# Neighbourhood attention: job pieces ahead of the values, turns behind other pieces, and VectorE's bias factor one unit ahead of its copies

## The chip, the cores and the metric

The kernel runs on the eight cores of one Trainium2 chip, one batch element on each core, with the same program and no exchange between the cores. The metric is the device time of the slowest core in microseconds (us), as a median over runs.

## The reference, cut to what matters

```python
x = x + 0.5 * swiglu(rmsnorm(x, ffn1_norm[l]), ...)
h = rmsnorm(x, mix_norm[l]); proj = h @ w_in[l]
y_na   = neighbourhood_attention(na_q, na_k, na_v, na_rpb[l]) @ w_br_na[l]    # 8 heads of 64, window 8 x 16, bias rpb
y_diff = ...; y_mem = ...                                                      # two more mixers
x = x + (g0 * y_na + g1 * y_diff + g2 * y_mem) @ w_out[l]                      # sigmoid gates g
x = x + 0.5 * swiglu(rmsnorm(x, ffn2_norm[l]), ...); return rmsnorm(x, final_norm)
```

The change touches the neighbourhood attention alone. A query at (row, column) of a 32 x 64 grid sees 8 x 16 keys around it. In the kernel the softmax is exp(score) times a table that holds exp(bias), zero outside the window; numerator and denominator come from one matmul against the values with a column of ones.

## The kernel before, in words

The stages follow each other: first feed-forward, memory attention and its merge, neighbourhood attention and its merge, differential attention and its merge, output projection, second feed-forward, final norm.

The neighbourhood stage goes over four pairs of heads (`hp`), each with four groups of four query tiles, each in five chunks of keys: 4 x 4 x 5 = 80 units `U`. The engines share the work of a unit, each in its own program order:

- TensorE (`pe_na`): in iteration U it issues `scores(U + 2)` (L934, into one of two PSUM pairs), then `values(U)` (L952, which waits until the bias factor of U is done), then the job pieces that a planner put into unit U.
- ScalarE (`act_na`): exp of the scores (L993), `exp(U)`. Query jobs that ended in unit W are copied out of PSUM (`queries`, L983) behind `exp(W + 2)`. Bias tables are made between (L979).
- VectorE (`dve_na`): `factor(U)` multiplies exp(U) by its table (L1027, one instruction of 1024 columns or two that make up 1024 together, fewer at chunk 4 of the first and last group). At the first unit of a group `normalised` (L1036, L1040) divides the finished sums of the group before, into `naO`. `copied` moves key jobs (L1009), value jobs (L1012) and turns (L1016) out of PSUM.

A job projects 512 tokens of q, k or v for the next groups or the next pair of heads, in 8 k-steps that the planner (`na_plan`) spreads over the units, about four to a unit and more at a group's last unit. A turn `T` transposes one group's output with four matmuls (L909). A value job's steps are L915, those of query and key jobs L919. Successive jobs alternate between two PSUM banks, so job J can't start before job J - 2 has been copied out:

```python
if k0 == 0:
    if J >= 2:
        need(J - 2)
```

A turn takes a bank in this series like any other job, and is put in as soon as no job is half done at or after the first unit of the next group. The planner's order has jobs ending at such a place, then the turn, then the next job, in twelve units: U = 5, 15, 36, 41 and 55, where a key or value job has ended in the same unit and another job follows the turn at once; U = 20, 25 and 46, where the same holds and the other job follows in the next unit; and U = 10, 31, 60 and 65, where the ended job is a query job, which ScalarE copies.

In VectorE's loop before, unit U runs `factor(U)`, then `normalised` at a group's first unit, then `copied` for the jobs whose last piece was in unit U - 1.

Of the kernel before, what the change touches and what calls it, by code (L numbers as in the profile page):

```python
# [142 lines left out]
def build_nc():  # L143
# [51 lines left out]
    def bkb(i):  # L195
        return bk(i).bitcast(BF16)
# [76 lines left out]
    with contextlib.ExitStack() as es:  # L273
# [541 lines left out]
        NU = 20  # L815
        na_jobs, na_index, na_turn, na_unit = [], {}, {}, {}

        def na_plan():

            queue, at, plan, left = na_job_list(), [NA_BEFORE, 0], [], 0.0  # L820
            for J in range(NA_BEFORE):
                na_jobs.append(queue[J])
            turns = []
            for U in range(4 * NU):
                pieces = []
                left += NA_PACE + (3.4 if U % 5 == 4 else -0.85)
                if U % 5 == 0 and U:
                    turns.append(U // 5 - 1)
                while True:
                    if at[1] == 0 and turns:  # L830
                        na_unit[len(na_jobs)] = U
                        pieces.append((len(na_jobs), 0, 4))
                        na_jobs.append(("T", turns[0] // 4, turns.pop(0)))
                        continue
                    if left < 1 or at[0] == len(queue) or (at[1] == 0 and queue[at[0]][1] > U // NU + 1):
                        break
                    if at[1] == 0:
                        na_jobs.append(queue[at[0]])
                    n = min(int(left), KD - at[1])
                    J = len(na_jobs) - 1  # L840
                    pieces.append((J, at[1], at[1] + n))
                    left -= n
                    at[1] += n
                    if at[1] == KD:
                        na_unit[J] = U
                        at = [at[0] + 1, 0]
                plan.append(pieces)
            assert at[0] == len(queue) and not turns
            na_jobs.append(("T", 3, 15))
            for J, job in enumerate(na_jobs):  # L850
                na_index[job] = J
            return plan

        na_pieces = na_plan()
# [8 lines left out]
        def na_done(J):  # L863
            return J + 1
# [22 lines left out]
        def pe_na(e):  # L887
            seen = {"a_qf": 0, "a_free": 0}

            def need(J):  # L890
                name, count = na_freed(J)
                if seen[name] < count:
                    e.wait_ge(sm[name], count)
                    seen[name] = count

            def job(J, k0, k1):
                kind, hp, n = na_jobs[J]
                bank = bk(na_bank[J])
# [3 lines that stand above are left out]
                    elif J == 1:  # L902
                        e.wait_ge(sm["g_y"], 30)
                    if kind == "q" and n == 0:
                        e.wait_ge(sm[f"wsl{hp % 2}"], wsl_due[4 + hp])
                if kind == "T":
                    e.wait_ge(sm["a_on"], 2 * n + 2)
                    for j in range(4):
                        ins = e.transpose(out=bkb(na_bank[J])[:, j * 128:(j + 1) * 128], in_=naO[n % 2][:, j, :],  # L909
                                          identity=identb[:])  # L910
                elif kind == "v":
                    for i in range(4 * k0, 4 * k1):
                        tt, k = i // KD, i % KD
                        t = 4 * n + tt
                        ins = e.matmul(bank[:, tt * 128:(tt + 1) * 128], lhsT=hT[:, k, t * 128:(t + 1) * 128],  # L915
                                       rhs=naw[hp % 2][2][:, k, :], start=(k == 0), stop=(k == KD - 1))
                else:
                    for k in range(k0, k1):
                        ins = e.matmul(bank, lhsT=naw[hp % 2][0 if kind == "q" else 1][:, k, :],  # L919
                                       rhs=hT[:, k, n * 512:(n + 1) * 512], start=(k == 0), stop=(k == KD - 1))  # L920
                if kind == "T" or k1 == KD:
                    ins.then_inc(sm["a_job"], 1)

            def scores(U):
                hp, g, c = U // NU, U % NU // 5, U % 5
                need(na_index["q", hp, g])
                if U >= 2:
                    e.wait_ge(sm["a_exp"], U - 1)
                o = 0
                for kt, t0, n, _ in chunks[g][c]:  # L930
                    need(na_index["k", hp, kt // 4])
                    for h in range(2):
                        r = slice(64 * h, 64 * h + 64)
                        ins = e.matmul(pairs[U % 2][:, 512 * h + 128 * o:512 * h + 128 * (o + n)],  # L934
                                       lhsT=nak[hp % 2][r, kt * 128:(kt + 1) * 128],
                                       rhs=naq[hp % 2][r, t0 * 128:(t0 + n) * 128], start=True, stop=True)
                    o += n
                ins.then_inc(sm["a_s"], 1)

            def values(U):  # L940
                hp, g, c = U // NU, U % NU // 5, U % 5
                e.wait_ge(sm["a_f"], U + 1)
                if c == 0 and U:
                    e.wait_ge(sm["a_on"], 2 * (U // 5))
                o = 0
                for kt, t0, n, _ in chunks[g][c]:
                    need(na_index["v", hp, kt // 4])
                    for t in range(t0, t0 + n):
                        for h in range(2):
                            first = c == 0 and h == 0 and t % 2 == 0  # L950
                            final = c == 4
                            ins = e.matmul(bk(t % 4 // 2)[:, (t % 2) * 130 + h * 65:(t % 2) * 130 + h * 65 + 65],  # L952
                                           lhsT=naE[U % 4][:, h, 128 * (o + t - t0):128 * (o + t - t0) + 128],
                                           rhs=nav[hp % 2][:, kt, h, :], start=first, stop=final, skip_group_check=True)
                    o += n
                ins.then_inc(sm["a_pv"], 1)

            for J in range(3):
                job(J, 0, KD)
            e.wait_ge(sm["g_sig"], 32)  # L960
            scores(0)
            scores(1)
            for J in range(3, NA_BEFORE):
                job(J, 0, KD)
            for U in range(4 * NU):
                if U + 2 < 4 * NU:
                    scores(U + 2)
                values(U)
                for J, k0, k1 in na_pieces[U]:
                    job(J, k0, k1)  # L970
            last = len(na_jobs) - 1
            pe_merge(e, 1, lambda: job(last, 0, KD), "a_free", na_freed(last)[1])
# [31 lines left out]
        def dve_na(e):  # L1004
            def copied(J):
                kind, hp, n = na_jobs[J]
                bank = bk(na_bank[J])
                if kind == "k":
                    e.tensor_copy(out=nak[hp % 2][:, n * 512:(n + 1) * 512], in_=bank  # L1009
                                  )._wait_ge(sm["a_job"], na_done(J)).then_inc(sm["a_free"], 1)  # L1010
                elif kind == "v":
                    e.tensor_copy(out=nav[hp % 2][:, 4 * n:4 * n + 4, :, 0:64],  # L1012
                                  in_=bank.rearrange("p (t h c) -> p t h c", t=4, h=2)
                                  )._wait_ge(sm["a_job"], na_done(J)).then_inc(sm["a_free"], 1)
                elif kind == "T":
                    e.tensor_copy(out=oT[:, hp, (n % 4) * 512:(n % 4 + 1) * 512], in_=bkb(na_bank[J])[:, 0:512]  # L1016
                                  )._wait_ge(sm["a_job"], na_done(J)).then_inc(sm["a_free"], 1)
# [29 lines left out]
            e.wait_ge(sm["a_one"], 2)  # L1047
            for J in range(NA_BEFORE - 1):
                copied(J)
            for U in range(4 * NU):  # L1050
                factor(U)
                if U == 0:
                    copied(NA_BEFORE - 1)
                if U % 5 == 0 and U:
                    normalised(U // 5 - 1)
                for J, W in na_unit.items():
                    if W + 1 == U:
                        copied(J)
# [505 lines left out]
```

## Time and profile before

| what | value |
|---|---|
| time, median of 3 runs | 1839.29 us (1838.84 to 1840.04) |
| profiled execution: time | 1838.65 us |
| profiled execution: span of the slowest core (core 0) | 1837.1 us |
| spans of the eight cores | 1832.3 to 1837.1 us |
| TensorE busy, all stages | 1786.2 us, 97% |
| VectorE, ScalarE busy | 794.4 us (43%), 716.4 us (39%) |
| mean granted TensorE clock | 0.995 to 0.997 |

The neighbourhood units run from 655 to 797 us of the span. The profile gives, for each group of instructions, the idle time of its engine just before it and what ended that idle time.

### The profile page before, as it was taken

To read this page: it belongs to the slowest core of one execution; us is meant where nothing else is said; L and a number is where in the kernel's file an instruction comes from. 1 tells how busy PE (TensorE), PEld (TensorE's weight loads), DVE (VectorE), ACT (ScalarE), POOL (GpSimd) and SP (SyncE) were. 2 spreads that over 40 slices of the span, in tenths; PEclk is the share of its full clock that TensorE was granted. 3 is DMA by queue.
4 is the path that set the end of the run, shared out by engine and by line. 5 is a ranking of instruction groups with operands and counts; after the bars stand their busy time and mean duration, and the time that the engine had idled before them with its cause. 6 is when DMAs were issued, how large, how long until landed. Compare 5 with 4: busy or idle time off the path is not lost.

```text
span 1837.1 us, 29117 instructions; the slowest of 8 cores (1832.3 to 1837.1 us)
## 1 busy us (share of the span) xinstructions
PE 1786.2 (97%) x11814; PEld 927.3 (50%) x11814; DVE 794.4 (43%) x1321; ACT 716.4 (39%) x998; POOL 137.4 (7%) x164
## 2 busy tenths in 40 slices
PE   7999999999999999999999999999999999999997
PEld 4444444444554455544577777654454444444443
DVE  3243332422743256655444544545552333314228
ACT  5610111021843266642387887852461101110125
POOL 1010000000011110025000000002100100000000
PEclk9999999999999999999999999999999999999999
DMA  9570413413042333055010101016620704134004
GB/s 176 141 92 1 56 25 46 58 23 35 12 53 24 46 36 53 2 52 49 9 19 2 19 2 19 2 11 85 72 41 7 92 0 52 29 47 58 1 1 184
DMA packets 128720, 79.53 MB, mean 43 GB/s; under 512 B 68880, under 2 KB 116400, under 8 KB 128592
## 3 DMA queue, kind: packets, MB, share of 16 engines
q0 software_dynamic: 123184, 59.03, 26.6%
q1 hardware_dynamic: 5408, 18.64, 3.1%
q8 instruction: 99, 1.62, 0.4%
q14 instruction: 29, 0.24, 0.0%
HBM read 128.28 MB, written 8.39 MB: 74 GB/s over the span
## 4 chain that ended last, share of the span: by engine, by line
PE 91%; ACT 4%; DVE 2%; DMA 1%; issue 1%; POOL 0%; DVEq 0%; SPq 0%; ACTq 0%; POOLq 0%
PE P L494 17%; PE B L440 16%; PE P L770 9%; PE P L456 8%; PE B L456 8%; PE B L1197 5%; PE B L781 4%; PE P L1181 4%; PE B L919 3%; PE P L1401 2%; ACT R L1274 2%; PE B L915 2%; PE B L1132 2%; PE B L655 2%; PE B L952 1%; PE B L1141 1%
## 5 line engine op out<-in xcount | busy, mean ns | idle before, releaser
L507 ACT ACTIVATE R<-B 128x512 f32<-128x512 f32 x176 | 105.0, 597 | 699.0 <-PE B L440 698.9
L440 PE MATMUL B<-hT,R 128*128 128x512 bf16 x1408 | 332.3, 379 | 2.5 <-DMA R<-ffn_w_gate 1.6
L494 PE MATMUL P<-R 128*128 128x512 bf16 x1408 | 313.0, 379 | 1.1 <-DVE xs L547 0.3
L1274 ACT ACTIVATE R<-P 128x1024 bf16<-128x1024 f32 x256 | 253.5, 1023 | 74.6 <-PE P L1181 38.1
L547 DVE SCALAR_TENSOR_TENSOR xs<-P,xs 128x512 f32<-128x512 f32 x256 | 176.8, 691 | 112.9 <-PE P L494 112.2
L440 PEld LDWEIGHTS B<-hT,R 128*128 128x128 bf16 x1408 | 137.1, 98 | 167.7 <-issue 4.4
L494 PEld LDWEIGHTS P<-R 128*128 128x128 bf16 x1408 | 132.1, 97 | 175.5 <-issue 28.9
L770 PE MATMUL P<-hT,R 128*128 128x512 bf16 x768 | 182.5, 382 | 0.0
L531 DVE TENSOR_TENSOR R<-B,R 128x512 bf16<-128x512 f32 x88 | 60.8, 691 | 245.4 <-PE B L456 238.0
L456 PE MATMUL B<-hT,R 128*128 128x512 bf16 x704 | 166.3, 379 | 0.1
L456 PE MATMUL P<-hT,R 128*128 128x512 bf16 x704 | 166.3, 379 | 0.0
L531 DVE TENSOR_TENSOR R<-P,R 128x512 bf16<-128x512 f32 x88 | 60.8, 691 | 236.4 <-PE P L456 224.3
L1197 PEld LDWEIGHTS B<-R 128*128 128x128 bf16 x2048 | 134.4, 98 | 52.1 <-DVE R L1308 1.6
L1197 PE MATMUL B<-R 128*128 128x129 bf16 x2048 | 158.9, 220 | 1.0 <-DVE R L1308 0.6
L799 ACT ACTIVATE R<-P,par 128x512 f32<-128x512 f32 x96 | 65.8, 687 | 184.1 <-DVE R L807 176.4
L807 DVE TENSOR_TENSOR R<-B,R 128x512 f32<-128x512 f32 (+1 forms) x96 | 66.3, 691 | 129.2 <-PE B L781 129.2
L770 PEld LDWEIGHTS P<-hT,R 128*128 128x128 bf16 x768 | 75.6, 99 | 91.7 <-issue 3.2
L1181 PE MATMUL P<-R 128*128 128x512 bf16 x384 | 114.1, 379 | 0.9 <-ACT R L1274 0.9
L456 PEld LDWEIGHTS B<-hT,R 128*128 128x128 bf16 x704 | 68.8, 98 | 83.4 <-issue 0.6
L456 PEld LDWEIGHTS P<-hT,R 128*128 128x128 bf16 x704 | 68.8, 98 | 82.6
L781 PE MATMUL B<-R 128*128 128x512 bf16 x384 | 98.4, 381 | 2.2 <-DVE R L1333 0.8
L993 ACT ACTIVATE R<-P 128x1024 bf16<-128x1024 f32 (+1 forms) x80 | 77.8, 980 | 46.1 <-PE P L934 46.1
(165 smaller groups left out, 1696.7 us busy)
## 6 DMA issues: line engine op xcount, KB each, us to landing
R<-ffn_w_gate POOLq DMA_DIRECT2D x22, 512.0 KB, 8.9
R<-ffn_w_up POOLq DMA_DIRECT2D x22, 512.0 KB, 11.5
R<-ffn_w_down POOLq DMA_DIRECT2D x6, 1536.0 KB, 19.1
y<-R SPq DMA_DIRECT2D x16, 512.0 KB, 2.6
R<-w_in POOLq DMA_DIRECT2D x28, 256.0 KB, 6.7
xs<-x SPq DMA_DIRECT2D x12, 512.0 KB, 7.6
R<-w_gate POOLq DMA_DIRECT2D x24, 256.0 KB, 4.5
R<-nab POOLq DMA_DIRECT2D x4, 768.0 KB, 7.3
```

The lines of the kernel that those rows point to most:

```text
L440: ins = e.matmul(bk(u % 2), lhsT=wgs[s][sl][:, k, cc * 128:(cc + 1) * 128], rhs=hT[:, k, n * 512:(n + 1) * 512], start=(k == 0), stop=(k = ...
L456: ins = e.matmul(bk(2 + u % 2), lhsT=wus[s][sl][:, k, cc * 128:(cc + 1) * 128], rhs=hT[:, k, n * 512:(n + 1) * 512], start=(k == 0), stop= ...
L494: ins = e.matmul(bk(4 + d % 2), lhsT=actT[:, c, t * 128:(t + 1) * 128], rhs=wds[gi % 2][:, c, j * 512:(j + 1) * 512], start=(c == 0), stop ...
L507: e.activation(out=sgs[u % 2], in_=bk(u % 2), func=AF.Silu)._wait_ge(sm[f"f{s}_gate"], u + 1).then_inc(sm[f"f{s}_silu"], 1)
L531: e.tensor_tensor(out=actT[:, cl, n * 512:(n + 1) * 512], in0=bk(2 + u % 2), in1=sgs[u % 2], op=ALU.mult)._wait_ge(sm[f"f{s}_up"], u + 1). ...
L547: e.scalar_tensor_tensor(out=xt, in0=bk(4 + d % 2), scalar=0.5, in1=xt, op0=ALU.mult, op1=ALU.add)._wait_ge(sm[f"f{s}_down"], d + 1).then_ ...
L770: ins = e.matmul(bk(3 + i % 3), lhsT=wgts[b][sl][:, k, :], rhs=hT[:, k, n * 512:(n + 1) * 512], start=(k == 0), stop=(k == KD - 1))
L781: ins = e.matmul(bk(i % 3), lhsT=wbrs[b][sl][:, k, :], rhs=oT[:, k, n * 512:(n + 1) * 512], start=(k == 0), stop=(k == 3))
L993: e.activation(out=naE[U % 4][:, :, 0:w], in_=pairs[U % 2][:, :].rearrange("p (h n) -> p h n", h=2)[:, :, 0:w], func=AF.Exp)._wait_ge(sm[" ...
L1181: ins = e.matmul(ps, lhsT=kk, rhs=ql if kt // 4 < n else qr, start=True, stop=True)
L1197: ins = e.matmul(banks[a // 3][:, (a % 3) * 129:(a % 3) * 129 + 129], lhsT=dE[U % 3][:, m * 512 + j * 128:m * 512 + j * 128 + 128], rhs=dv ...
L1274: e.activation(out=dE[U % 3], in_=pairs[U % 2][:, :], func=AF.Exp, bias=-SLOPES[blk // 4] * 512.0 * abs(kt // 4 - blk % 4))._wait_ge(sm["d ...
```

## The change

There are three edits. The planner puts a turn at a group's first unit behind at least one other piece, where there is one to be had. TensorE issues, at a group's first unit, the pieces that stand ahead of the turn before `values(U)` and no longer behind it. VectorE runs `factor` one unit ahead: `factor(0)` ahead of the loop, then in unit U first `normalised`, then `factor(U + 1)`, then the copies of the jobs that ended in unit U - 1.

```diff
@@ na_plan
-                    if at[1] == 0 and turns:
+                    if at[1] == 0 and turns and (pieces or U % 5 or left < 1 or at[0] == len(queue)):
@@ pe_na
                 if U + 2 < 4 * NU:
                     scores(U + 2)
+                ahead = 0
+                if U % 5 == 0:
+                    while ahead < len(na_pieces[U]) and na_jobs[na_pieces[U][ahead][0]][0] != "T":
+                        ahead += 1
+                for J, k0, k1 in na_pieces[U][:ahead]:
+                    job(J, k0, k1)
                 values(U)
-                for J, k0, k1 in na_pieces[U]:
+                for J, k0, k1 in na_pieces[U][ahead:]:
                     job(J, k0, k1)
@@ dve_na
             for J in range(NA_BEFORE - 1):
                 copied(J)
+            factor(0)
             for U in range(4 * NU):
-                factor(U)
+                if U % 5 == 0 and U:
+                    normalised(U // 5 - 1)
+                if U + 1 < 4 * NU:
+                    factor(U + 1)
                 if U == 0:
                     copied(NA_BEFORE - 1)
-                if U % 5 == 0 and U:
-                    normalised(U // 5 - 1)
                 for J, W in na_unit.items():
                     if W + 1 == U:
                         copied(J)
```

Followed through, the planner's edit changes one place of its list: at U = 50 the turn stood ahead of the first four steps of the query job `q30` (pair 3, tokens 0 to 511), and goes to U = 51, behind that job's last step. All other pieces keep their units and their order in the list. With the second edit, the pieces ahead of the turn at 15 of the 16 first units (all but U = 75, which has only a turn) are issued ahead of `values(U)`.

## Rows read from the trace of the kernel before

**Rows 1.** The page's first part: busy time, share and instructions of each engine.

```profile
PE 1786.2 (97%) x11814; PEld 927.3 (50%) x11814; DVE 794.4 (43%) x1321; ACT 716.4 (39%) x998; POOL 137.4 (7%) x164
```

**Rows 2.** Groups by line, 655 to 796 us: busy, mean, idle before and releasers.

```profile
L919 PE MATMUL B<-hT,R 128*128 128x512 bf16 x230 | 58.7, 378 | 3.2 <-ACT R L983 3.2
...
L952 PE MATMUL B<-R 128*128 128x65 bf16 x603 | 32.5, 195 | 2.9 <-DVE R L1027 1.9 <-DVE R L1040 1.0
L915 PE MATMUL B<-R,hT 128*128 128x128 bf16 x448 | 31.1, 219 | 3.3 <-DVE R L1009 2.0 <-DVE R L1012 1.3
```

**Rows 3.** Timeline of unit 5: start, length, engine, instruction, idle before.

```profile
665.95 0.39 PE L934 MATMUL P<-R 64*128 64x384 bf16 x4
...
666.27 0.42 PE L952 MATMUL B<-R 128*128 128x65 bf16 x8
666.38 1.02 ACT L993 ACTIVATE R<-P 128x1024 bf16<-128x1024 f32 x1 [0.77 <-PE P L934]
...
666.53 0.38 PE L919 MATMUL B<-hT,R 128*128 128x512 bf16 x1
...
666.75 0.39 PE L909 MATMUL B<-identb,R 128*128 128x128 bf16 x4
666.95 0.69 DVE L1009 CAST R<-B 128x512 bf16<-128x512 f32 x1 [0.98 <-PE B L919]
667.55 0.41 DVE L1016 COPY R<-B 128x512 bf16<-128x512 bf16 x1
...
667.78 0.83 PE L915 MATMUL B<-R,hT 128*128 128x128 bf16 x12 [0.65 <-DVE R L1009]
667.89 0.75 DVE L1027 TENSOR_TENSOR R<-R 128x768 bf16<-128x768 bf16 x2
```

**Rows 4.** ScalarE's timeline: exp(17), (22), (27), (38), (43), (48), (57).

```profile
685.30 1.02 ACT L993 ACTIVATE R<-P 128x1024 bf16<-128x1024 f32 x1 [1.42 <-PE P L934]
...
694.76 1.02 ACT L993 ACTIVATE R<-P 128x1024 bf16<-128x1024 f32 x1 [0.81 <-PE P L934]
...
703.30 1.02 ACT L993 ACTIVATE R<-P 128x1024 bf16<-128x1024 f32 x1 [0.60 <-PE P L934]
...
723.30 1.02 ACT L993 ACTIVATE R<-P 128x1024 bf16<-128x1024 f32 x1 [0.55 <-PE P L934]
...
732.53 1.02 ACT L993 ACTIVATE R<-P 128x1024 bf16<-128x1024 f32 x1 [0.30 <-PE P L934]
...
741.96 1.02 ACT L993 ACTIVATE R<-P 128x1024 bf16<-128x1024 f32 x1 [0.52 <-PE P L934]
...
757.92 1.02 ACT L993 ACTIVATE R<-P 128x1024 bf16<-128x1024 f32 x1 [0.71 <-PE P L934]
```

**Rows 5.** TensorE's timeline: the job behind each turn, units 15, 21, 26, 36, 41, 47, 55.

```profile
687.16 0.38 PE L915 MATMUL B<-R,hT 128*128 128x128 bf16 x4 [0.66 <-DVE R L1012]
...
696.59 1.05 PE L915 MATMUL B<-R,hT 128*128 128x128 bf16 x16
...
705.34 0.83 PE L915 MATMUL B<-R,hT 128*128 128x128 bf16 x12
...
724.93 0.61 PE L915 MATMUL B<-R,hT 128*128 128x128 bf16 x8 [0.65 <-DVE R L1012]
...
734.36 0.38 PE L915 MATMUL B<-R,hT 128*128 128x128 bf16 x4 [0.65 <-DVE R L1009]
...
743.80 1.05 PE L915 MATMUL B<-R,hT 128*128 128x128 bf16 x16
...
759.40 0.83 PE L915 MATMUL B<-R,hT 128*128 128x128 bf16 x12 [0.70 <-DVE R L1009]
```

**Rows 6.** Timeline: exp(53) on ScalarE, first piece of job k30 (unit 52) on TensorE.

```profile
751.31 1.02 ACT L993 ACTIVATE R<-P 128x1024 bf16<-128x1024 f32 x1
...
752.80 0.81 PE L919 MATMUL B<-hT,R 128*128 128x512 bf16 x3
```

**Rows 7.** Stretch 795 to 799 us: busy by engine, then granted clock, DMA share, GB/s.

```profile
795.00:799.00 4.00, 3.30 (x19) 1.65 (x20) 1.86 (x7) 1.46 (x2) 0.00 (x0) 0.57 0.36 35
```

## The prediction

> **What bounds the kernel now.** I read the page first. TensorE is busy for 97% of the span [rows 1], so what the change can win or lose is time in which TensorE stands still. Next come the groups by line of the neighbourhood units, from 655 to 796 us, to see how much of that there is and who ends it. It is little. TensorE waits 3.3 us for VectorE's copies ahead of value jobs, 3.2 us for ScalarE's query copies ahead of key jobs, and 2.9 us ahead of the values, of which 1.9 us for the factor and 1.0 us for the normalised output [rows 2]. That is 9.4 us in all. The 3.3 us of the first wait fall in five units (5, 15, 36, 41, 55), about 0.65 us in each [rows 3, 5].
>
> The timeline of one such place shows the mechanism. In unit 5 TensorE issues the scores of unit 7 at 665.95, the values of unit 5 at 666.27, the last step of key job k03 at 666.53 and the turn at 666.75. Then it stands for 0.65 us and begins the next value job at 667.78. VectorE was idle and waiting for that key job: it starts the copy at 666.95, within the last matmul's modelled length, and takes 0.69 us. The matmul follows 0.14 us after the copy's end (666.95 + 0.69 = 667.64). Only after the copies, at 667.89, does VectorE multiply the exp of unit 7 by its bias, although that exp was finished at 666.38 + 1.02 = 667.40 [rows 3]. The reader should keep the two paths apart. A copy out of the bank hangs on the job that has just ended, and a factor hangs on scores, exp and the factor before it. Before the change the copy stood ahead of factor(7) in VectorE's queue.
>
> **VectorE's edit.** The copies of jobs that ended in unit W used to stand behind factor(W + 1). Now they stand behind factor(W + 2). Factor(W + 2) needs exp(W + 2), and the scores for it are issued by TensorE only at the top of iteration W, the very iteration in which the job ends. So a wait is added, and behind the waiting factor stands the copy that TensorE needs for its next job. Its length runs as follows.
>
> - The end of the exp to the start of a factor is a handoff from one engine to another. The nearest row is the one from the copy to the matmul, 0.14 us [rows 3], and I take that. The bounds are 0 and three times that value.
> - A whole factor lasts as long as a copy of 0.69, and the next instruction starts 0.60 after the copy's start (666.95 to 667.55) [rows 3]. I use 0.60. A factor in two parts spans 0.75 [rows 3], less the same overlap of 0.08 gives 0.67.
> - The copy takes 0.69, and 0.14 passes to the matmul.
>
> So TensorE can go on at the exp's end + 1.57 (whole: 0.14 + 0.60 + 0.69 + 0.14) or + 1.64 (two parts). Unit 5: 667.40 + 1.64 = 669.04 against 667.78, so +1.26 us [rows 3]. For the other seven the exp's end is its start + 1.02 [rows 4], and TensorE's present start is in [rows 5]:
>
> - unit 15, whole: 686.32 + 1.57 = 687.89 against 687.16, +0.73
> - unit 20: 695.78 + 1.57 = 697.35 against 696.59, +0.76
> - unit 25, two parts: 704.32 + 1.64 = 705.96 against 705.34, +0.62
> - unit 36, two parts: 724.32 + 1.64 = 725.96 against 724.93, +1.03
> - unit 41, two parts: 733.55 + 1.64 = 735.19 against 734.36, +0.83
> - unit 46, two parts: 742.98 + 1.64 = 744.62 against 743.80, +0.82
> - unit 55, whole: 758.94 + 1.57 = 760.51 against 759.40, +1.11
>
> The sum is 7.16 us. Three of these (20, 25, 46) have no marked wait today. There the copy is just covered by the next unit's scores and values, and that cover is too short for the longer path.
>
> The page "VectorE: DVE Perf Modes" of the Trainium skill, section "The DRAIN you can't avoid", says that an operation starts only when the one before has left the pipeline. Read against recorded ends, this would lengthen each of the eight paths by 0.08 to 0.09 us and the sum by about 0.7 us. The trace does not agree in that form: recorded starts are 0.60 us apart under a length of 0.69 [rows 3].
>
> The edit gives nothing back in the same stretch. Factors are not late except at the tail, where units have no job pieces. There the values wait 1.9 us for factors [rows 2], but each factor then waits for its exp, and an exp of 1.02 us a unit [rows 4] is longer than scores and values together (665.95 to 666.53, 0.58 us [rows 3]). ScalarE paces that tail, so an earlier place in VectorE's queue is worth nothing there, or at best the few tenths by which turn copies stand in its way. I take 0 and bound the gain at 0.7 us. The order of normalised against the factors around it stays as it was, so its 1.0 us stays.
>
> In units without a turn the delayed copy is hidden by the other bank's job. From the scores' start the new path needs 0.43 (665.95 to 666.38) + 1.02 + 1.57 = 3.02 us [rows 3]. The closest place is the job that ends in unit 28. From the top of that iteration to the next user of its bank there are two scores and values (0.58 us each, below) and, by the planner's list, four and five steps of 0.22 us (666.53 to 666.75 [rows 3]): 3.14 us, a margin of 0.1. Units 33 and 38 come next with ten steps, 3.36 us. If handoffs took 0.3 us more than I assume, unit 28 would cost 0.2 us, and the eight places 0.3 us each, 2.4 us.
>
> **TensorE's edit.** Moving the tail of a job ahead of the values ends that job 0.26 us earlier (values: 666.27 to 666.53 [rows 3]) and puts 0.26 us of work between it and its successor. By itself that would take 0.26 us off the waits of units 5, 15 and 55, 0.8 us. With VectorE's edit it takes off nothing, since the copy is then held by the exp, whose scores are issued ahead of both. For the same reason it does nothing for units 10, 60 and 65: ScalarE copies a query job behind exp(W + 2), and that exp's scores don't move. Unit 31 isn't moved at all, since it isn't a group's first. The four keep their 3.2 us [rows 2]. The instructions are the same ones and cost nothing more. No transfer is issued from them; GpSimd's weight loads wait for jobs that end within 0.3 us of their present place, many units ahead of need.
>
> **The planner's edit.** One turn goes from unit 50 to unit 51. The bank series shifts by one, so key job k30 in unit 52 now waits for query job q30, which ScalarE copies behind exp(53), and no longer for a turn. That exp ends at 751.31 + 1.02 = 752.33. A copy as long as VectorE's, 0.69, and 0.14 give 753.16 against a start of 752.80 [rows 6]: +0.36 at most, 0 at least. I take 0.2, as consecutive instructions overlap by about 0.1.
>
> **Sum.** 7.2 + 0.2 = 7.4 us. The profiled execution took 1838.65 us for a span of 1837.1 us and lies 0.64 us under the median. It goes to about 1846.0 us and the median to 1839.3 + 7.4 = 1846.7 us. All of it should reach the end, as TensorE is busy 97% of the span and the waits that follow are for engines that take their work from TensorE and shift with it.
>
> **Rivals.**
>
> 1. The clock falls as well. TensorE would now stand 0.65 + 1.26 = 1.9 us in unit 5, and nearly 1.8 us in unit 55. Behind the tail of this stage, which has its waits close together, the granted clock of 795 to 799 us is 0.57 [rows 7]: about 3.4 us at the lower level (1.2 GHz), where work takes twice as long, so 1.7 us lost in a fall. One to three such falls give 1848.4 to 1851.8 us. Against it: the jobs around the new waits are dense, while the stretch before the fall was sparse. The page "TensorE: Matmul & The Clock Gate", section "HAM oscillation — how this bites in real kernels", says that waits between matmuls can throttle the array; rows 7 agree that a fall happens in this kernel. Chance 0.12.
> 2. Part of the delay is hidden. VectorE's handoff from the exp is faster or the exps come earlier than in the rows, and the three units without a marked wait stay covered: 7.2 less 0.76 + 0.62 + 0.82 leaves 5.0, and 0.2 off each of the other five 4.0. Time 1843.3 to 1844.5 us. The rows speak against it, since exp(22), (27) and (48) each followed an idle ScalarE and can't come earlier. Chance 0.09.
> 3. Not slower. The factor costs the copy nothing, because its exp has ended before the job does, and only the 0.26 us of cover stay: 3 x 0.26 = 0.8 us gained, 0.7 us more at the tail, 1838 to 1839 us. It decides at the point where the exp ends 0.74 us (handoff and factor) or more before the job's last matmul. In unit 5 it ends 0.87 us after that matmul's start (667.40 against 666.53), so it misses by over a microsecond [rows 3]. Chance 0.07.
>
> The forecast itself has 0.72.
>
> **How the numbers follow.** A measurement of this kernel can tell about 0.2%, 3.7 us, from no change. The forecast's own range is 7.4 less 2 (0.7 gained at the tail, handoffs shorter by 0.14 at eight places, 0.2 for the planner) to plus 2.4 (longer handoffs), 1844.7 to 1849.1. Taking in the nearer halves of rivals 1 and 2, the range is 1843.8 to 1850.5. Slower by over 0.2%: forecast, rival 1 and half of rival 2, 0.88. Within: 0.10. Faster: 0.02.
>
> **What would show it.** In the trace after, the idle time ahead of L915 goes from 3.3 us to about 10 us. L1009 and L1012 start right behind an L1027 at all eight places, TensorE stands 1.9 us in unit 5, the wait for L983 stays at 3.2 to 3.5 us, and the stretch from 655 us to the merge's first gate is 7 us longer. If the copies start ahead of the factor's end, or if TensorE's wait in unit 5 is under 1 us, the main step is wrong. If the stage grows by 7 us and the whole by clearly more, look at the clock.

## The result and the profile after

The changed kernel takes 1849.61 us (median of 6 runs, 1848.72 to 1850.36), against 1839.53 us for the kernel before on the same chips. The ratio is 1.0056, with a 95% interval of 1.0044 to 1.0068: slower by 10.3 us (8.1 to 12.5). In some executions of every kernel the cores of one die or of both are granted a lower clock and the time is longer; all times here are medians of the other executions alone. The forecast was +7.4 us and 1846.7 us. The time lies inside the stated range of 1843.8 to 1850.5 us, but 0.5 us above the forecast's own range, in the band of 1848.4 to 1851.8 us that the prediction gave to its first rival, the clock.

The groups by line of the changed kernel, 655 to 806 us, against [rows 2]. L1015 and L1018 are now the copies of keys and values, L989 that of queries, L1033 the factor, L999 the exp.

```profile
L1033 DVE TENSOR_TENSOR R<-R 128x1024 bf16<-128x1024 bf16 (+3 forms) x112 | 54.9, 516 | 59.8 <-ACT R L999 59.6
L919 PE MATMUL B<-hT,R 128*128 128x512 bf16 x212 | 54.5, 379 | 4.6 <-ACT R L989 4.0
L952 PE MATMUL B<-R 128*128 128x65 bf16 x600 | 33.4, 199 | 2.3 <-DVE R L1033 1.3 <-DVE R L1046 1.0
L915 PE MATMUL B<-R,hT 128*128 128x128 bf16 x448 | 33.2, 227 | 9.8 <-DVE R L1015 6.8 <-DVE R L1018 3.0
```

TensorE's wait for VectorE's copies went from 3.3 to 9.8 us, 6.5 us more. This trace lacks some matmul records (212 of L919 against 230 [rows 2]), so I count the added time between starts below and not in idle time. Unit 5 in the same trace, against [rows 3]:

```profile
665.74 0.39 PE L934 MATMUL P<-R 64*128 64x384 bf16 x4
...
666.07 0.39 PE L919 MATMUL B<-hT,R 128*128 128x512 bf16 x1
...
666.18 1.02 ACT L999 ACTIVATE R<-P 128x1024 bf16<-128x1024 f32 x1 [0.77 <-PE P L934]
666.29 0.41 PE L952 MATMUL B<-R 128*128 128x65 bf16 x8
...
666.54 0.38 PE L909 MATMUL B<-identb,R 128*128 128x128 bf16 x4
667.30 0.76 DVE L1033 TENSOR_TENSOR R<-R 128x768 bf16<-128x768 bf16 x2 [1.54 <-ACT R L999]
667.98 0.68 DVE L1015 CAST R<-B 128x512 bf16<-128x512 f32 x1
668.58 0.41 DVE L1022 COPY R<-B 128x512 bf16<-128x512 bf16 x1
...
668.81 0.83 PE L915 MATMUL B<-R,hT 128*128 128x128 bf16 x12 [1.88 <-DVE R L1015]
```

The key job's last step is at 666.07, ahead of the values as the change has it. VectorE stands idle for 1.54 us with that job finished in front of it, because the factor of unit 7 is next in its queue and the exp ends only at 667.20. The factor starts 0.10 us after the exp's end, the copy 0.68 us after the factor, and the next job 0.15 us after the copy's end. From scores to next job it is 3.07 us, where it was 1.83 us [rows 3].

The other starts behind a turn on TensorE, against [rows 5], in the order of units 15, 21, 26, 36, 41, 47, 52 and 55:

```profile
690.38 0.38 PE L915 MATMUL B<-R,hT 128*128 128x128 bf16 x4 [1.36 <-DVE R L1018]
...
700.55 1.05 PE L915 MATMUL B<-R,hT 128*128 128x128 bf16 x16 [0.71 <-DVE R L1015]
...
709.89 0.83 PE L915 MATMUL B<-R,hT 128*128 128x128 bf16 x12 [0.56 <-DVE R L1015]
...
730.47 0.61 PE L915 MATMUL B<-R,hT 128*128 128x128 bf16 x8 [1.66 <-DVE R L1018]
...
740.70 0.38 PE L915 MATMUL B<-R,hT 128*128 128x128 bf16 x4 [1.45 <-DVE R L1015]
...
750.94 1.05 PE L915 MATMUL B<-R,hT 128*128 128x128 bf16 x16 [0.77 <-DVE R L1015]
...
760.32 0.59 PE L919 MATMUL B<-hT,R 128*128 128x512 bf16 x2 [0.36 <-ACT R L989]
...
767.78 0.83 PE L915 MATMUL B<-R,hT 128*128 128x128 bf16 x12 [1.46 <-DVE R L1015]
```

Counted from the scores of unit W + 2 to the next job in either trace, units 5, 15, 20, 25, 36, 41, 46 and 55 take 1.24, 0.71, 0.74, 0.59, 1.00, 0.79, 0.80 and 1.08 us more, 6.95 us in all. The row at 760.32 is one to read with care. It shows two steps where [rows 6] show three, and the scores behind it start at 760.84: the first step, 0.22 us, has no record, and its absence lengthens the marked wait (on core 7, where all three steps have records, TensorE stands for 0.14 us, too short to be marked). From the scores of unit 52 (755.90; 748.77 before) to those of unit 55 (760.84; 753.54 before) the changed kernel takes 4.94 us against 4.77: unit 52 costs 0.17 us. So the waits add 7.1 us. The rise of L919's wait from 3.2 to 4.0 us comes from such gaps too; on core 7 it is 3.2 us in both kernels. Some expectations below were written with 0.4 us for unit 52 and 7.3 us for the sum, before I had seen this.

What is left is the clock, whose granted level falls from 2.4 to 1.2 GHz for a while; I call this a fall. Busy time, granted clock and DMA of the changed kernel in two stretches of 10 us, behind the waits of units 5 and 55:

```profile
core 0: us, PE busy (x) PEld busy (x) DVE busy (x) ACT busy (x) POOL busy (x), PEclk, DMA share, GB/s
665.00:675.00 10.00, 8.06 (x91) 5.29 (x91) 4.57 (x11) 4.08 (x5) 0.00 (x0) 0.83 0.01 2
765.00:775.00 10.00, 8.34 (x111) 6.49 (x110) 4.46 (x10) 3.81 (x5) 0.00 (x0) 0.83 0.01 2
```

A mean of 0.83 is 3.4 of 10 us at 1.2 GHz instead of 2.4. Seven of the eight cores have one or two such falls between 655 and 785 us, ten in all; before the change none had one there. Nine of the ten come with the waits of units 5 (four cores) and 55 (five cores): they begin between 0.1 us ahead of the end of the wait and 1.3 us behind it. The tenth is on core 6, in unit 36, at 728.96 us. There TensorE stood twice:

```profile
725.80 0.39 PE L934 MATMUL P<-R 64*128 64x384 bf16 x4
727.50 0.41 PE L952 MATMUL B<-R 128*128 128x65 bf16 x8 [1.31 <-issue]
...
729.23 1.01 PE L915 MATMUL B<-R,hT 128*128 128x128 bf16 x8 [0.66 <-DVE R L1018]
```

The first wait, 1.31 us ahead of the values, is one for which the profile shows no releaser, and no other core has it. The other seven cores stand once in unit 36, 1.66 us for the copy, and have no fall there. I took the length of the stage from each core's timeline, from the first scores to the merge's first gate:

| kernel | stage, mean of 8 cores | lowest and highest | falls between 655 and 785 us |
|---|---|---|---|
| before | 146.2 us | 146.1, 146.3 | none |
| changed | 155.6 us | 153.9, 157.0 | 10 on 7 cores |

From that gate to the first gate of the last merge the mean core takes 420.6 us against 419.8 us; six cores have a fall of 6.8 us about 800 us, across the end of the stage, where three cores had one of 3.4 us before. So the mean core loses 9.4 us in the stage and 0.8 us behind it, 10.2 us, close to the 10.3 us measured for the slowest core. The cores of the changed kernel also show what a fall costs. With all the waits and no fall the stage takes 153.2 us (the experiment with idle matmuls, below). Core 7, with one fall and none at the end, takes 154.6 us, core 5, with two, 156.2 us, and core 2, with only the one at the end, 153.9 us. That is 1.4 to 1.5 us for a fall among the units and 0.7 us for what the one at the end takes from the stage. Ten falls and six of those ends, spread over eight cores, are about 1.8 and 0.5 us, which with 7.0 us of waits make 9.3 of the 9.4 us.

### The profile page after: what moved, and what is told of

It reads as the page before. It is cut to its first block, busy times and chain, and to the rows that moved or that the text cites. A ratio compares the mean times of both kernels' runs of the same rounds, so it can differ in the third digit from the quotient of the medians.

```text
span 1848.2 us, 28911 instructions; the slowest of 8 cores (1841.4 to 1848.2 us)
## 1 busy us (share of the span) xinstructions
PE 1778.0 (96%) x11608; PEld 931.5 (50%) x11814; DVE 794.5 (43%) x1321; ACT 716.4 (39%) x998; POOL 136.6 (7%) x164
## 4 chain that ended last, share of the span: by engine, by line
PE 90%; ACT 4%; DVE 2%; issue 2%; DMA 1%; DVEq 0%; POOL 0%; SPq 0%; ACTq 0%; POOLq 0%
PE P L494 17%; PE B L440 16%; PE P L770 9%; PE P L456 8%; PE B L456 8%; PE B L1205 5%; PE B L781 4%; PE P L1189 4%; PE B L919 2%; PE P L1409 2%; ACT R L1282 2%; PE B L915 2%; PE B L1140 2%; PE B L655 1%; PE B L1149 1%
## 5 line engine op out<-in xcount | busy, mean ns | idle before, releaser
L494 PE MATMUL P<-R 128*128 128x512 bf16 x1379 | 310.5, 379 | 2.9 <-DVE xs L547 0.5
L1189 PE MATMUL P<-R 128*128 128x512 bf16 x349 | 106.6, 379 | 3.3 <-ACT R L1282 1.1
L999 ACT ACTIVATE R<-P 128x1024 bf16<-128x1024 f32 (+1 forms) x80 | 78.0, 982 | 56.5 <-PE P L934 56.4
```

Source lines behind the costliest of these rows:

```text
L494: ins = e.matmul(bk(4 + d % 2), lhsT=actT[:, c, t * 128:(t + 1) * 128], rhs=wds[gi % 2][:, c, j * 512:(j + 1) * 512], start=(c == 0), stop ...
L999: e.activation(out=naE[U % 4][:, :, 0:w], in_=pairs[U % 2][:, :].rearrange("p (h n) -> p h n", h=2)[:, :, 0:w], func=AF.Exp)._wait_ge(sm[" ...
L1189: ins = e.matmul(ps, lhsT=kk, rhs=ql if kt // 4 < n else qr, start=True, stop=True)
```

## The experiments

All are timed against the kernel before, on the same chip; "+9.6 us" and the like are worked out from the ratio. The theory: the loss is the wait for copies that stand behind factor(W + 2), 7.1 us with unit 52, and the rest is what the clock loses through those waits. The rivals: the order of the pieces on TensorE is needed for the loss; running the factor ahead costs in all units; the rest is another wait.

**VectorE's edit alone.** The kernel before with this:

```diff
+            factor(0)
             for U in range(4 * NU):
-                factor(U)
-                if U == 0:
-                    copied(NA_BEFORE - 1)
                 if U % 5 == 0 and U:
                     normalised(U // 5 - 1)
+                if U + 1 < 4 * NU:
+                    factor(U + 1)
+                if U == 0:
+                    copied(NA_BEFORE - 1)
```

Expected: 

> The kernel before with VectorE's edit alone (factor ahead of the copies). Theory: the whole loss comes from the copies behind factor(W + 2) at eight places, about 7 us, plus what the clock takes where TensorE then stands still. The starts behind the turns are 3.0 to 3.07 us after the scores of unit W + 2, as in the changed kernel, whatever the order of values and pieces. So 1846.5 to 1850 us, 7 to 10.5 us over the kernel before. Rival: the loss needs the order of the pieces as well (values ahead of the turn), then this one stays under +3.7 us.

Measured: 1848.3 us, ratio 1.0052 (1.0039 to 1.0065), +9.6 us. Its timeline of unit 5, on its slowest core:

```profile
665.54 0.39 PE L934 MATMUL P<-R 64*128 64x384 bf16 x4
665.87 0.42 PE L952 MATMUL B<-R 128*128 128x65 bf16 x8
666.12 0.38 PE L919 MATMUL B<-hT,R 128*128 128x512 bf16 x1
666.34 0.39 PE L909 MATMUL B<-identb,R 128*128 128x128 bf16 x4
668.61 0.90 PE L915 MATMUL B<-R,hT 128*128 128x128 bf16 x12 [1.89 <-DVE R L1009]
```

The values stand ahead of the key job again, and the next job still comes 3.07 us after the scores. At the other seven places it comes 3.00 to 3.07 us after them, as in the changed kernel. The edit is sufficient for the loss, and the rival is out. On the two cores without a fall inside the units the stage takes 153.0 and 153.2 us, 7 us more than before.

**The planner's and TensorE's edits alone.** The changed kernel with VectorE's loop of before, the reverse of the diff above.

Expected: 

> The changed kernel with VectorE's loop of before: the planner's and TensorE's edits alone. Theory: 0.26 us off the waits of units 5, 15 and 55, and 0.2 to 0.4 us more at unit 52, so -0.6 to -0.2 us, which timing can't tell from the kernel before (1838.9 to 1839.3 us). The wait ahead of L915 goes from 3.3 to about 2.5 us. Rival (the order of the pieces is what costs): +3 us or more.

Measured: 1838.4 us, ratio 0.9997 (0.9987 to 1.0006). The order of pieces costs nothing that can be measured. The group of the value jobs, 653 to 796 us, shows the three shorter waits:

```profile
L915 PE MATMUL B<-R,hT 128*128 128x128 bf16 x467 | 32.4, 219 | 2.6 <-DVE R L1015 1.5 <-DVE R L1018 1.1
```

In its unit 5 the wait is 0.41 us, where it was 0.65 us [rows 3]: the 0.26 us of cover are real where no exp holds the copy.

**Copies first at eight places.** The changed kernel with this:

```diff
+            first = [5, 15, 20, 25, 36, 41, 46, 55]
...
-                if U + 1 < 4 * NU:
+                if U + 1 < 4 * NU and U - 1 not in first:
                     factor(U + 1)
...
                     if W + 1 == U:
                         copied(J)
+                if U - 1 in first:
+                    factor(U + 1)
```

Expected: 

> The changed kernel with the copies ahead of factor(W + 2) at the eight places only (W = 5, 15, 20, 25, 36, 41, 46, 55), and behind it in all other units. Theory: the loss is made at these eight places alone, so 1838.5 to 1839.5 us, as the kernel before. Rival: running the factor ahead costs in other units too (late bank, ScalarE's queue), then 1 to 3 us of the loss stay.

Measured: 1838.0 us, ratio 0.9995 (0.9985 to 1.0005). The group of the value jobs, 655 to 796 us, stands at 2.2 us of waits, where the changed kernel has 9.8:

```profile
L915 PE MATMUL B<-R,hT 128*128 128x128 bf16 x448 | 31.2, 219 | 2.2 <-DVE R L1018 1.1 <-DVE R L1015 1.1
```

Eight of VectorE's orders carry the whole loss, and the factor ahead in the other units costs nothing that can be measured.

**Idle matmuls in the waits.** The changed kernel, with TensorE at work behind the turn:

```diff
+            fill = {5: 7, 15: 5, 20: 2, 25: 2, 36: 6, 41: 5, 46: 2, 55: 5}
+            def filler(U):
+                e.wait_ge(sm["a_exp"], U + 2)
+                for _ in range(fill[U]):
+                    e.matmul(pairs[(U + 3) % 2][:, 0:512], lhsT=identb[:], rhs=hT[:, 0, 0:512], start=True, stop=True)
...
                     job(J, k0, k1)
+                    if na_jobs[J][0] == "T" and U in fill:
+                        filler(U)
```

Expected: 

> The changed kernel with idle matmuls behind the turn at the eight places (7, 5, 2, 2, 6, 5, 2 and 5 of 128x512, 0.22 us each, into a PSUM pair whose exp is done), so that TensorE is at work while it waits for the copy. They leave the result as it is, and end before the copy does. Theory that the part beyond 7.3 us is the clock: the falls of the clock inside the neighbourhood units, 3.4 us each behind the waits of units 5 and 55, are gone, and the time is 1846 to 1847.5 us, 2 to 3 us under the changed kernel. Rival (the extra is another wait): as the changed kernel, 1849 to 1850 us.

Measured: 1845.59 us, ratio 1.0038 (1.0025 to 1.0051), +7.0 us, against +10.3 us for the changed kernel, and 0.4 us under the expected range. The two intervals overlap a little, so the traces have to decide. Unit 5 on its slowest core, and the granted clock of core 0 over the units:

```profile
665.47 0.39 PE L941 MATMUL P<-R 64*128 64x384 bf16 x4
...
666.49 1.67 PE L929 MATMUL P<-hT,identb 128*128 128x512 bf16 x7
668.54 0.66 PE L915 MATMUL B<-R,hT 128*128 128x128 bf16 x9 [0.37 <-DVE R L1024]
```

```profile
core 0: us, PE busy (x) PEld busy (x) DVE busy (x) ACT busy (x) POOL busy (x), PEclk, DMA share, GB/s
655.00:785.00 130.00, 122.08 (x1384) 69.69 (x1403) 76.39 (x183) 80.47 (x98) 6.70 (x8) 1.00 0.21 26
```

The next job still comes 3.07 us after the scores, so the copies' delay is untouched. What has changed is that TensorE works through it, and no core has a fall between 655 and 785 us. Five cores have none at the end of the units either, and their stage takes 153.2 to 153.4 us against 146.2 before. That is the bare delay, 7.0 us, beside 7.1 us counted from the starts. The 155.6 us of the changed kernel's mean core are 2.4 us more. The mean over all eight cores is 153.4 us here, and 419.7 us behind the stage against 420.6: 3.1 us less than in the changed kernel together, about the 3.3 us between the two ratios.

**Which waits bring the clock down.** Two kernels split the eight places into parts that cost nearly the same by waits alone. Both are the changed kernel with the copies behind the factor only at the units in `late`:

```diff
+            late = [5, 36, 55]               # and, in the other kernel, [15, 20, 25, 41, 46]
...
-                if U + 1 < 4 * NU:
+                if U + 1 < 4 * NU and U - 1 in late:
                     factor(U + 1)
...
                         copied(J)
+                if U + 1 < 4 * NU and U - 1 not in late:
+                    factor(U + 1)
```

The three longest, expected: 

> The changed kernel with the copies behind factor(W + 2) only at W = 5, 36 and 55 (the three longest new waits, 1.9, 1.7 and 1.5 us) and ahead of it elsewhere. By the starts in the changed kernel's trace the copies cost 1.24 + 1.00 + 1.08 = 3.3 us, the planner's shift adds 0.4 and unit 15 gives 0.3 back: +3.4 us over the kernel before by waits alone. Theory that long waits bring the clock's falls: falls inside the units as in the changed kernel, 1.5 to 2.5 us more, so +5 to +6 us, 1844.5 to 1845.5 us. Rival (the falls come from the sum of all waits, or at no particular wait): +3.4 to +4.5 us, and about as much as the companion run with the other five.

The five others, expected: 

> The same with the copies behind the factor only at W = 15, 20, 25, 41 and 46 (waits of 0.6 to 1.5 us). Costs by the starts in the trace: 0.71 + 0.74 + 0.59 + 0.79 + 0.80 = 3.6 us, the planner's shift 0.4, less 0.5 that units 5 and 55 give back: +3.5 us by waits alone. Theory: no fall of the clock between 655 and 785 us, so +3 to +4 us, 1842.5 to 1843.5 us. Rival: as much as the run with the three longest, falls included.

Measured: ratio 1.0023 (1.0013 to 1.0034), +4.2 us, for the three, and 1.0018 (1.0008 to 1.0028), +3.3 us, for the five. The difference in time is too small for these intervals, and the first is under the 5 to 6 us that I expected. The clock tells them apart. The stretch 655 to 785 us on core 4, first with the three, then with the five:

```profile
655.00:785.00 130.00, 120.51 (x1371) 69.72 (x1368) 77.62 (x185) 80.24 (x98) 6.69 (x8) 0.97 0.21 26
```

```profile
655.00:785.00 130.00, 120.29 (x1401) 68.82 (x1399) 78.10 (x188) 82.39 (x100) 6.69 (x8) 1.00 0.22 26
```

With the three longest all eight cores have a fall in this stretch (seven of them behind the wait of unit 55, three behind that of unit 5, none behind that of unit 36) and a mean stage of 151.2 us. With the five others no core has one, and the mean stage is 149.7 us. So the falls don't come with the sum of the waits, but with single places, units 5 and 55. The length of the wait alone doesn't pick them out either. TensorE stands 1.66 us in unit 36 in the changed kernel, in the one with VectorE's edit alone and in this one, on 23 cores with no fall behind it. In the first two of these it stands as long in unit 55 (0.20 + 1.46 and 0.47 + 1.19 us), and 11 of 16 cores have a fall there.

**A version that takes the waits away.** The kernel before, VectorE's loop unchanged, with the tail of the ended job ahead of the scores, and ScalarE's copy of the four query jobs ahead of exp(W + 2):

```diff
             for U in range(4 * NU):
+                ahead = 0
+                if any(na_jobs[J][0] == "T" for J, _, _ in na_pieces[U]):
+                    while na_jobs[na_pieces[U][ahead][0]][0] != "T":
+                        ahead += 1
+                for J, k0, k1 in na_pieces[U][:ahead]:
+                    job(J, k0, k1)
                 if U + 2 < 4 * NU:
                     scores(U + 2)
                 values(U)
-                for J, k0, k1 in na_pieces[U]:
+                for J, k0, k1 in na_pieces[U][ahead:]:
                     job(J, k0, k1)
...
+            early = [J for J in na_unit if na_jobs[J][0] == "q" and na_jobs[J + 1][0] == "T" and na_unit[J + 1] == na_unit[J]]
             for U in range(4 * NU):
+                for J in early:
+                    if na_unit[J] + 2 == U:
+                        queries(J)
```

Expected: 

> A version of the kernel before that takes the waits behind turns away: in every unit with a turn TensorE issues the ended job's last pieces ahead of scores(U + 2), and scores, values and the turn (0.9 us) then cover the copy of 0.69 us + 0.14 us; the four query jobs ahead of a turn are copied by ScalarE ahead of exp(W + 2), not behind it. VectorE's loop is that of before. Theory: the 6.5 us of waits for L1009, L1012 and L983 shrink to under 1 us, so 1833 to 1834.5 us. Rival: scores issued 0.2 to 0.7 us later make exp and factor late and the values wait instead, then over 1837 us.

Measured: 1834.8 us, ratio 0.9967 (0.9955 to 0.9980), faster by 6.1 us than the kernel before (1840.5 us on this chip), and 0.9% under the changed one (1.0056 / 0.9967 = 1.0089). Its groups by line, 655 to 792 us, and its unit 5:

```profile
L919 PE MATMUL B<-hT,R 128*128 128x512 bf16 x231 | 57.1, 378 | 0.0
...
L952 PE MATMUL B<-R 128*128 128x65 bf16 x608 | 33.2, 197 | 2.5 <-DVE R L1037 1.3 <-DVE R L1050 1.1
L915 PE MATMUL B<-R,hT 128*128 128x128 bf16 x448 | 31.0, 219 | 1.7 <-issue 0.9 <-DVE R L1019 0.7
```

```profile
666.48 0.39 PE L934 MATMUL P<-R 64*128 64x384 bf16 x4
666.58 0.69 DVE L1019 CAST R<-B 128x512 bf16<-128x512 f32 x1 [0.30 <-PE B L919]
...
666.80 0.42 PE L952 MATMUL B<-R 128*128 128x65 bf16 x8
...
667.06 0.38 PE L909 MATMUL B<-identb,R 128*128 128x128 bf16 x4
...
667.42 0.83 PE L915 MATMUL B<-R,hT 128*128 128x128 bf16 x12
```

The waits of 3.3 and 3.2 us for copies [rows 2] are gone but for 0.7 us; for the 0.9 us marked "issue" the profile shows no releaser, and five cores have no such wait. In unit 5 the copy runs under scores, values and turn, and the next job follows the turn with no marked wait. The 0.7 us are in unit 55: there VectorE has normalised, another copy and a factor ahead of the copy that TensorE needs. Later scores made next to nothing late: on the cores without a fall at the end the values wait 1.8 us for factors and 1.1 us for normalised, against 1.9 and 1.0 us before.

The same with eight idle matmuls in the last units' waits:

```diff
+                for _ in range({73: 1, 75: 4, 78: 3}.get(U, 0)):
+                    need(na_index["T", 3, 13])
+                    e.matmul(bk(2), lhsT=identb[:], rhs=hT[:, 0, 0:512], start=True, stop=True)
                 values(U)
```

Expected: 

> The same version with eight idle matmuls of 128x512 in the waits of the last units (1 at unit 73, 4 at 75, 3 at 78, into a bank that is free). They leave the result as it is. Theory: the clock's fall at the end of the units (3.4 to 6.8 us on some cores) goes, which gives 0 to 1.5 us over the version without them, too little to be told by timing alone but to be seen in the granted clock. Rival: the idle matmuls push the chain of exps, +0.5 us.

Measured: 1833.24 us, ratio 0.9959 (0.9946 to 0.9971). The clock falls between 780 and 792 us, on six cores without the idle matmuls, are on none with them. The gain of 1.5 us is within the two intervals and so not established by time. It is the lowest time of the versions tried.

## Why the prediction was right or wrong

**Which wait and where: right.** The added wait is VectorE's for an exp whose scores go out at the top of the same iteration. The copies stand behind factor(W + 2) at the eight places named. VectorE's edit alone makes the loss, and with the copies first at these eight places it is gone.

**Its size: right within 0.3 us.** Forecast 7.16 us, found 6.95 us. The handoff from exp to factor is 0.10 us in unit 5, where I took 0.14, and the one from copy to matmul 0.15 us; eight times the difference of 0.03 us would be the 0.2 us that is missing. The rule of the page "VectorE: DVE Perf Modes" of the Trainium skill, section "The DRAIN you can't avoid", read against recorded ends, would have given an estimated 0.7 us more. The trace after again shows the next start ahead of the recorded end (0.60 us under 0.68, at 667.98 and 668.58). I had left out half of what that section says: a next operation that isn't held starts earlier, and these starts agree with that.

**The planner's term: right.** 0.2 us forecast, 0.17 us found.

**TensorE's order: right.** Beside VectorE's edit it is worth nothing, as the starts behind the turns are the same with and without it. By itself the three waits shrink by about 0.25 us each.

**The tail: right.** On the two cores of the changed kernel without a fall at the end the values wait 1.8 us for factors, where they waited 1.8 and 1.9 us before. The 1.3 us of the other six cores go with their fall: TensorE is slower there and so waits less. In the prediction's words an earlier factor "is worth nothing there".

**The clock: wrong.** The step that failed is the price of the waits themselves: the sum put the clock at nothing. I gave the falls 0.12 as a rival and left them out of the 7.4 us. The reason given, that the jobs around the new waits are dense, does not hold: nine falls came with the waits of units 5 and 55, with full job pieces on both sides of them, and a tenth in unit 36 of one core. They cost about 1.8 us in the stage of the mean core. The longer falls about 800 us take another 0.5 us from the stage and some of the 0.8 us behind it. These can't be laid to the eight waits alone, as the traces of the two kernels without them (the planner's and TensorE's edits alone, and copies first at eight places) have falls of 6.8 us there too, on two and on four cores. The page "TensorE: Matmul & The Clock Gate" of the Trainium skill, section "HAM oscillation — how this bites in real kernels", which I had cited for the rival, says that waits between matmuls can throttle the array again, and the falls behind units 5 and 55 agree. The rival's own figures were near: 1.7 us for a fall, where 1.4 to 1.5 were found. The metric is the slowest of eight cores, so something that strikes some cores and not others belongs in the likeliest case.

**The total.** The forecast of +7.4 us names the waits alone and is right for them. The measured +10.3 us lies outside the forecast's own range, and the stated range reaches it only because it took in half of the clock's rival. So the case that I held likeliest is not the one that came.

Left open: why the same wait brings a fall on one core and not on another, and why units 5 and 55 bring falls where unit 36 with a wait of 1.66 us does not. The waits at one place were not varied in length, nor was the work around them. The 1.31 us on core 6 have no cause in the profile. The kernel with the three longest waits is 0.9 us slower than its companion by time and 1.5 us by its mean stage, and the intervals are too wide to tell these apart.

## What to carry to other kernels

Before an instruction is moved ahead in an in-order queue, ask what its input hangs on at that moment. Here the input was issued by the very engine that needed what now stood behind it, so each short job paid the whole loop of scores, exp and factor. Work with an early input (the copy) goes ahead of work with a late one, and cover can be gained where the producer sits: ending the job before the scores are issued hid every copy but one. And a wait on TensorE can cost more than its length. Here waits of 1.7 to 1.9 us at two places cost some cores another 1.4 to 1.5 us each, and one of 1.66 us at a third place cost none, so the granted clock of each core is to be read behind each wait.

## What the runs showed of the hardware that was not expected

- In the changed kernel, the one with VectorE's edit alone and the one with the three longest waits, 9 of 24 cores had a fall of 3.4 us with the wait of unit 5 (1.88 us) and 18 of 24 with that of unit 55 (1.66 us in two parts, or 1.82 us). Behind the wait of unit 36 (1.66 us) none of 23 had one. Unit 41, with 1.45 us, and unit 15, with 1.36 us, had none in any kernel here.
- Seven idle matmuls in the wait of unit 5 (1.67 us), and two to six at the other places, left no fall on any of the eight cores between 655 and 785 us. They cost nothing: the next job comes 3.07 us after the scores with and without them.
- On one core, once, TensorE stood 1.31 us ahead of the values with nothing in the profile that it waited for, and the clock fell 1.5 us later.
